# Low-rank gate product in four column groups of the array, and a later load of the last taps

**Trace summary.** How to read it: one execution, slowest core, us unless ns; L and a number is a source line. 1 busy time by engine, 2 the same in 40 slices (tenths; PEclk the granted TensorE clock), 3 DMA queues, 4 the chain that set the end, 5 groups by cost and what they waited for, 6 DMA issues and landing times.

```text
span 1447.5 us, 19222 instructions; the slowest of 8 cores (1441.1 to 1447.5 us)
## 1 busy us (share of the span) xinstructions
PE 1411.2 (97%) x6557; PEld 638.1 (44%) x6690; DVE 822.2 (57%) x1041; ACT 606.3 (42%) x1017; POOL 130.8 (9%) x224
## 2 busy tenths in 40 slices
PE   8998999999999999999999999999999999999998
PEld 3433444444444444444444444444444444444443
DVE  5755565655553455445585555675554355545567
ACT  6645675545420443044454333345441044204454
POOL 5211111210100010001000001000100001000100
PEclk9999999999999999999999999999999999999999
DMA  9965235535330321232265333266113112311214
GB/s 230 185 150 102 45 74 76 95 71 87 59 59 1 45 51 25 35 44 51 27 105 88 44 44 59 37 102 110 32 27 59 21 25 51 59 17 28 51 55 178
DMA packets 136705, 97.89 MB, mean 68 GB/s; under 512 B 83089, under 2 KB 120225, under 8 KB 136610
## 3 DMA queue, kind: packets, MB, share of 16 engines
q0 software_dynamic: 50768, 57.76, 24.1%
q1 hardware_dynamic: 85840, 38.90, 12.9%
q10 hardware_dynamic: 2, 0.00, 0.0%
HBM read 117.69 MB, written 8.39 MB: 87 GB/s over the span
## 4 chain that ended last, share of the span: by engine, by line
PE 94%; ACT 2%; issue 1%; DMA 1%; DVE 1%; SPq 0%; DVEq 0%; ACTq 0%
PE PS L856 42%; PE PS L879 21%; PE PS L900 11%; PE PS L732 6%; PE PS L913 4%; PE PS L778 3%; PE PS L627 3%; DMA X<-x 1%; PE PS L760 1%; PE PS L636 1%; PE PS L617 1%; PE PS L770 1%; DVE gl_s L1312 0%; ACT gl_sb L1043 0%; PE PS L623 0%
## 5 line engine op out<-in xcount | busy, mean ns | idle before, releaser
L856 PE MATMUL PS<-xn,wring 128*128 128x512 bf16 x2758 | 606.0, 379 | 3.1
L856 PEld LDWEIGHTS PS<-xn,wring 128*128 128x128 bf16 x2816 | 275.5, 98 | 332.3 <-issue 0.3
L879 PE MATMUL PS<-wring,hh 128*128 128x512 bf16 x1380 | 303.4, 379 | 1.5
L1215 DVE TENSOR_TENSOR X<-X,PS 128x512 f32<-128x512 f32 x256 | 173.6, 685 | 139.1 <-PE PS L879 116.7
L1148 ACT ACTIVATE ffn_ga<-PS,vecs_sb 128x1024 f32<-128x1024 f32 x88 | 97.9, 1112 | 272.4 <-PE PS L856 272.2
L879 PEld LDWEIGHTS PS<-wring,hh 128*128 128x128 bf16 x1408 | 137.8, 98 | 166.1
L1157 ACT ACTIVATE ffn_ga<-ffn_ga 128x1024 f32<-128x1024 f32 x88 | 92.9, 1056 | 248.4 <-DVE ffn_ga L1456 248.4
L1460 DVE TENSOR_TENSOR hh<-ffn_ga,PS 128x1024 bf16<-128x1024 f32 x88 | 107.5, 1221 | 117.9 <-ACT ffn_ga L1157 117.9
L900 PE MATMUL PS<-xn,wring 128*128 128x512 bf16 x753 | 165.1, 379 | 0.8
L1453 DVE SCALAR_TENSOR_TENSOR ffn_ga<-ffn_ga,vecs_sb 128x1024 f32<-128x1024 f32 x88 | 113.0, 1285 | 76.0 <-ACT ffn_ga L1155 71.4
L1456 DVE SCALAR_TENSOR_TENSOR ffn_ga<-ffn_ga,vecs_sb 128x1024 f32<-128x1024 f32 x88 | 113.1, 1285 | 11.0 <-DVE ffn_ga L1453 2.3
(11 more groups left out here) (102 smaller groups left out, 868.5 us busy)
## 6 DMA issues: line engine op xcount, KB each, us to landing
wring<-f_w_up POOLq DMA_DIRECT2D x14, 1024.0 KB, 12.5
wring<-f_w_down POOLq DMA_DIRECT2D x44, 256.0 KB, 7.5
X<-x SPq DMA_DIRECT2D x16, 512.0 KB, 5.5
out<-X SPq DMA_DIRECT2D x16, 512.0 KB, 2.6
wring<-f_w_up POOLq DMA_DIRECT2D x8, 768.0 KB, 9.7
wring<-b_w_in POOLq DMA_DIRECT2D x12, 512.0 KB, 8.8
wring<-a_w_in POOLq DMA_DIRECT2D x8, 512.0 KB, 27.5
X<-x POOLq DMA_DIRECT2D x8, 512.0 KB, 20.8
```

Source lines behind the costliest of these rows:

```text
L856: ins = mm(self.PS[:, b0 + t, :], w[:, kc, jb * 128:(jb + 1) * 128], self.XN[:, kc, c:c + 512], start=(kc == 0), stop=(kc == KC - 1))
L879: ins = mm(self.PS[:, PB[k % 8], :], self.H[:, c, i * 128:(i + 1) * 128], self.row(("d", layer, t, c))[:, n * 512:(n + 1) * 512], start=(c ...
L1215: self.nc.vector.tensor_tensor(xs, xs, self.PS[:, b, :], ALU.add).then_inc(self.v_add, 1)
```

**Starting point.**

- time, median of 3 runs: 1444.42 us (1444.4 to 1444.95)
- profiled execution: time, span of the slowest core: 1448.86 us, 1447.5 us
- spans of the 8 cores: 1441.1 to 1447.5 us
- granted TensorE clock, mean of each core: 0.995 to 0.997
- busy: TensorE, VectorE, ScalarE, GpSimd: 97%, 57%, 42%, 9%
- chain that ended last: TensorE 94%, ScalarE 2%, DMA 1%, VectorE 1%

**Computes.**

```python
proj = x @ w_in                                  # q | k | v | r | gl, gl has 16 columns
log_a = log_sigmoid(gl @ w_gate_up + b_gate) / 16        # 16 -> 512 columns
cum = cumsum(log_a, axis=2); tot = cum[:, :, -1]         # within chunks of 64
k_dec = k * exp(tot - cum)
state = exp(tot) * state + k_dec^T v             # per chunk
o = q state
...
g, u = split(h @ w_up); x = x + (silu(dwconv3(g, taps)) * u) @ w_down
```

**Modification.** The 8 feature blocks of the low-rank product are dealt to four groups of 32 array columns: group j adds blocks 2j and 2j+1 into partitions 32j to 32j+31 of the bank, and the order is one block of each group, then the other. The weights of each block are padded from 16 to 32 columns with zeros, so the product leaves four partial sums on 128 partitions. The copy takes all 128 partitions, and w_gate_up is held four times, padded with zeros to 32 rows each, so that the second product adds the partial sums. PACK grows from 256 to 384 columns, WGU from 16 to 128 rows. The 66 columns of taps of the second layer's MLP get no place of their own any more: they are loaded over the mask after the last scan, and ScalarE and VectorE wait for them in layer 1.

```diff
+NV0 = VC["f_conv10"]
...
-        self.vecs = sb("vecs_sb", [128, NV], F32)
+        self.vecs = sb("vecs_sb", [128, NV0], F32)
...
+        self.taps = self.mask[:].bitcast(F32)[:, 0:NV - NV0]
+
-        self.GL = sb("gl_gl", [16, 512], BF16)
-        self.WGU = sb("gl_wgu", [16, 512], BF16)
-        self.PACK = sb("gl_pack", [128, 256], BF16)
-        self.WGL = self.PACK[:, 0:128].rearrange("p (k c) -> p k c", c=16)
-        self.ident = self.PACK[:, 128:256]
+        self.GL = sb("gl_gl", [128, 512], BF16)
+        self.WGU = sb("gl_wgu", [128, 512], BF16)
+        self.PACK = sb("gl_pack", [128, 384], BF16)
+        self.WGL = self.PACK[:, 0:256].rearrange("p (k c) -> p k c", c=32)
+        self.ident = self.PACK[:, 256:384]
...
     def vcol(self, name, j=0):
         c = VC[name] + j
+        if c >= NV0:
+            return self.taps[:, c - NV0:c - NV0 + 1]
         return self.vecs[:, c:c + 1]
...
-        dma(out=self.vecs[:], in_=self.vecs_d).then_inc(self.d_vec, 16)
+        dma(out=self.vecs[:], in_=self.vecs_d[:, 0:NV0]).then_inc(self.d_vec, 16)
...
         for i in range(13, 16):
             turn_xn(NF0 + i)
+        sp.wait_ge(self.v_scan, 8)
+        dma(out=self.taps, in_=self.vecs_d[:, NV0:NV]).then_inc(self.d_taps, 16)
         gamma(2, 0, NF0)
...
         def gate(s, b):
             normed(4 * s + 3)
-            for kc in range(KC):
-                ins = mm(PS[0:16, b, :], self.WGL[:, kc, :], XN[:, kc, seg(s)], start=(kc == 0), stop=(kc == KC - 1))
+            for half in range(2):
+                for j in range(4):
+                    kc = 2 * j + half
+                    ins = mm(PS[32 * j:32 * j + 32, b, :], self.WGL[:, kc, :], XN[:, kc, seg(s)], start=(half == 0),
+                             stop=(half == 1), tile_position=(0, 32 * j))
             ins.then_inc(self.p_gl, 1)
...
-            scalar.copy(self.GL[:], PS[0:16, b, :]).then_inc(self.a_gl, 1)
+            scalar.copy(self.GL[:], PS[:, b, :]).then_inc(self.a_gl, 1)
...
+    wgu = np.zeros((4, 32, 512), dtype=np.float32)
+    wgu[:, 0:16] = np.asarray(inp["a_w_gate_up"][0], dtype=np.float32)
+    wgu = wgu.reshape(128, 512)
```

More of the change, by code:

```diff
@@ L122, in __init__ @@
         self.a_w_in = dt("a_w_in", [D, PROJ_A], F32, kind="ExternalInput").ap()
-        self.a_wgu = dt("a_wgu", [16, 512], F32, kind="ExternalInput").ap()
-        self.pack_d = dt("pack", [128, 256], F32, kind="ExternalInput").ap()
+        self.a_wgu = dt("a_wgu", [128, 512], F32, kind="ExternalInput").ap()
+        self.pack_d = dt("pack", [128, 384], F32, kind="ExternalInput").ap()
         self.a_w_out = dt("a_w_out", [D, D], F32, kind="ExternalInput").ap()
@@ L214, in semaphores @@
         self.d_gam = [s("d_gamma%d" % i) for i in range(2)]
-        self.d_vec, self.d_pack, self.d_wgu = s("d_vecs"), s("d_pack"), s("d_wgu")
+        self.d_vec, self.d_pack, self.d_wgu, self.d_taps = s("d_vecs"), s("d_pack"), s("d_wgu"), s("d_taps")
         self.d_wqk = [s("d_wqk%d" % i) for i in range(4)]
@@ L1143, in act_unit @@
         act.wait_ge(self.p_g, at + 1)
+        if layer:
+            act.wait_ge(self.d_taps, 16)
         if at >= 2:
@@ L1445, in dve_unit @@
         A, G = self.A[u % 2], self.G[u % 2]
+        if layer:
+            dve.wait_ge(self.d_taps, 16)
         if hh == 0:
@@ L1502, in make_in_maps @@
         put("f_conv1%d" % t, inp["f_conv"][1][t])
[L1503 to L1507, removed]
+    wgu = np.zeros((4, 32, 512), dtype=np.float32)
+    wgu[:, 0:16] = np.asarray(inp["a_w_gate_up"][0], dtype=np.float32)
+    wgu = wgu.reshape(128, 512)
+    pack = np.zeros((128, 384), dtype=np.float32)
+    pack[:, 0:256].reshape(128, KC, 32)[:, :, 0:16] = np.asarray(inp["a_w_in"][0], dtype=np.float32)[:, PROJ_A - 16:].reshape(
+        KC, 128, 16).transpose(1, 0, 2)
+    pack[:, 256:384] = np.eye(128, dtype=np.float32)
     gam = np.ascontiguousarray(np.stack([np.asarray(v, dtype=np.float32) for v in (
```

**Forecast.** TensorE was taken to set the pace for most of the first 180 us, after a start waiting for x. Terms: -4.9 (product) + 0.7 (start) + 0.8 (hidden) = -3.4 us, giving 1441.0 us, range 1438.5 to 1444.8.

**After the run.** About level: a run takes 0.21% less time than it did.

The changed kernel takes 1442.04 us in the median against 1444.9 us; the ratio is 0.9979 with a 95% interval of 0.9972 to 0.9986, that is 3.0 us less (2.0 to 4.0). The profiled execution took 1441.58 us, with a span of 1440.3 us on the slowest core (1435.3 to 1440.3 over the cores). Executions in which the cores of one die show a lower granted clock (0.86 to 0.94 instead of 0.995; the two here took 1533.88 and 1642.84 us) are left out of all ratios and differences, and of the medians of the experiments.

What follows compares the result with a forecast made beforehand.

Steps and rivals of the forecast that it cites:

- An estimate of 0.6 us for the product: Low-rank product, once per segment: four column groups overlap, two rounds of 0.23 us plus mode change; saves 1.2, 4.9 in all.
- The low clock of the second segment stays for the work that follows: Second segment's low-rank product, 3.40 us at half clock before: following work stays slow, so no more saving is counted there.
- About 0.8 us of the 4.9 is hidden behind waits for other engines: Of the 4.9 us saving, about 0.8 is lost where the earlier product only waits longer for ScalarE or VectorE.
- The padded weights delay the start: Start, ended by the load of x: 295 kB more at 230 GB/s cost up to 1.3 us, 0.7 taken.
- The second product and the copy keep their columns: Second product and copy after the low-rank product: columns unchanged, no term in the sum.
- Later taps give little back: Loads at the start: moving the taps later gives little back against the padded weights; no size given.
- The way to the other side: No overlap, full 1.3 us at start, some 3 us slow-clock wait: 1448.7 us; slower by over 0.2% given 0.08.

**Why the prediction was right.**

The forecast was 1441.0 us, 3.4 us less than before; measured were 3.0 us less (2.0 to 4.0). The main cause is the one named: the four column groups of the low-rank product overlap. With the eight matmuls put back into one group, and the loads, the taps and a second product over 128 rows kept, the product was back at 1.83 us and the time at 1.0002 of the old kernel's (0.9992 to 1.0012); with the overlap it takes 0.55 us and the ratio is 0.9979.

Point by point:

- *An estimate of 0.6 us for the product (two rounds of four matmuls and a change of mode), 1.2 us saved in each segment.* It measured 0.55, so 1.28 saved. The estimate came from a neighbour on the same engine, the read of the state, that already alternated two column groups. There are two rounds of four, and the four need not be neighbours in the order of issue, as the kernel has them. With the two blocks of each group issued one behind the other it took 0.56 us, and the time was the same (0.9972, 0.9962 to 0.9983). The Trainium skill, "TensorE: Matmul & The Clock Gate", section "Part 3: Packing small matmuls", says that matmuls start and end strictly in program order; by a strict order this sequence would need five rounds, 1.15 us at the 0.23 us that one matmul takes in the rows here, and the measurement decides against that.
- *The low clock of the second segment stays for the work that follows, so no more than 1.2 us is counted there.* So it did on the slowest core: the product took 0.98 us at half clock in place of 3.4, and the eight matmuls after it 2.62 instead of 1.73. From the low-rank product of the second segment to that of the third the cores gained 1.55 us in the mean (17.28 to 15.73), not 2.4.
- *About 0.8 us of the 4.9 is hidden behind waits for other engines.* Mis-sized: it is nearly the whole first segment, 1.28. There ScalarE reads the fifth tile of x before it takes the exponentials of the gate, and that tile's load decides. With the first segment alone put back into one group, the time stayed (0.9976, 0.9966 to 0.9987), and a first product 1.7 us longer in the mean of the cores moved the second segment by 0.3.
- *The padded weights delay the start, 0.7 us of up to 1.3.* The size was right, the reason is not shown. The low-rank product of the second segment started 0.71 us later in the mean of the cores (40.02 to 40.73) and the fifth tile was read 0.55 us later (21.34 to 21.89). The delay is more than scatter: in all six runs with changed weights that tile was read at 21.75 to 22.25, in both with the old ones at 21.34 and 21.38. It is asked for no later (9.5 us before, 9.2 after, in the mean), its load takes longer, 12.7 us instead of 11.9. But with two thirds of the extra bytes taken away it was still read at 21.75 us, and with longer rows for the vectors as well at 21.86. Since the cores of one execution differ by 0.7 to 2.2 us there, the share of the bytes is not settled, and what else in the early queue makes the delay is left open.
- *The second product and the copy keep their columns, and are given no change of time.* The second product gained: 0.97 to 0.86 us, and 0.1 more ahead of it, where TensorE no longer goes from 128 rows to 16 and back (over 32 rows it took 0.96, over 128 rows with all eight matmuls of the low-rank product in one group 0.86). The prediction had left this out; it is 0.2 us per segment, on the three segments that count 0.6.
- *Later taps give little back.* They give nothing: with that part alone on the old kernel the ratio was 0.9996 (0.9987 to 1.0006).

With the measured terms, three segments at 1.28 + 0.2 less 0.7 are 3.7 us, inside the interval of 2.0 to 4.0. The mean of all eight cores' spans, which the last core to end does not decide, comes nearer: 1438.2 us for the changed kernel over its runs, and 1441.8 for the kernel before in the runs beside the experiments, 3.6 less. Two errors in the sum, too little hidden (0.8 for 1.28) and no gain of the second product (0.6), nearly cancelled; that the total came so close is in part luck.

The way to the other side (the groups do not overlap, the start pays its full 1.3 us, and a later load of x costs one more wait: 1448.7 us) did not come. With one group, where the start was late too, the time was 1445.55 us: without the overlap the gain is lost, and little more.

**What to carry to other kernels.**

A product with few output rows can be cut along its contraction into the idle column groups, and the partial sums need no step of their own where a second product follows that contracts over them anyway: here 1.83 us became 0.55, and the copy of 128 partitions took 0.58 us where 16 had taken 0.57. Before counting every instance, look what the consumer does next: the instance whose consumer first waits for a load gave almost nothing. And small loads ahead of a start that waits for transfers are to be measured over all cores, and over more than one execution, since one core's rows moved by more than the effect.

**What the runs showed that I had not expected.**

Eight matmuls in four column groups took 0.55 us dealt one to each group and 0.56 us with both of a group in a row. And a matmul over 16 or 32 rows between matmuls over 128 rows cost 0.1 us at each change here: four of them took 0.97 us over 16 rows, 0.96 over 32 and 0.86 over 128, at the full clock.
